# A pooling mixer whose window means are computed by matmuls with band matrices

### What does this kernel compute?

```python
POOL_WINDOWS = (2, 4, 8, 16)

def _pool_mixer(h, w_pool, scale):
    b, l, d = h.shape
    hf = h.astype(F32)
    cs = jnp.concatenate([jnp.zeros((b, 1, d), F32), jnp.cumsum(hf, axis=1)], axis=1)
    t = jnp.arange(l)
    parts = []
    for gi, win in enumerate(POOL_WINDOWS):
        sl = slice(gi * POOL_GW, (gi + 1) * POOL_GW)
        lo = jnp.clip(t - win // 2, 0, l)
        hi = jnp.clip(t + win // 2, 0, l)
        cnt = (hi - lo).astype(F32)[None, :, None]
        csg = cs[:, :, sl]
        parts.append((csg[:, hi] - csg[:, lo]) / cnt - hf[:, :, sl])
    dlt = jnp.stack(parts, axis=2)
    y = jnp.einsum('blgc,gce->blge', dlt, w_pool.astype(F32)).reshape(b, l, d) * scale.astype(F32)
    return y.astype(h.dtype)
```

### Which lines change?

The turning matmuls and the scaling ahead of the means go away in the pooling layer. For each channel tile TensorE multiplies the tile of xhat, as stationary operand, by a band matrix that holds the inverse counts (one matmul of 128 columns, two of 256), and by minus the identity (three of 128 columns), so that turning, mean and negated row come out in two banks. ScalarE applies scale and shift to the mean (two instructions), VectorE adds the scaled negated row (two), and ScalarE and VectorE then make the two pieces (two each), which also take the shift out again. The matrices are plain f32 and are loaded by GpSimd's queue into the buffer of the modulation weights at the end of the block before. The parts of the next weight unit are interleaved, one at a time, on ScalarE and VectorE. The memset of hpad and its buffers are gone.

```diff
-    hpad = place("hpad", [P, KT, POOL_W], at=region_r)
-    pool_tmp = place("pool_tmp", [P, 3, POOL_W], at=region_r + 14 * KB)
-    inv_count = place("inv_count", [P, 4, POOL_OUT], at=region_r + 36 * KB)
+    pool_means = place("pool_means", [P, POOL_MEANS], at=region_m)
+    neg_eye, mean_prompt, mean_sample = pool_means[:, 0:P], pool_means[:, P:P + 4 * TP], pool_means[:, P + 4 * TP:POOL_MEANS]
+    pool_mean = place("pool_mean", [P, 2, T], at=region_r + 12 * KB)
+    pool_diff = place("pool_diff", [P, 2, T], at=region_r + 15 * KB)
+    neg_shift = at_small[:, 48:64].rearrange("p (k c) -> p k c", c=2)
+    POOL_BANKS = ((6, 7), (1, 3))
...
+                        if f == 5 and first:
+                            sp.wait_ge(tr_ready, KT * 3)
...
-        def pool_setup(r):
-
-            pool.dma_start(inv_count[:].rearrange("p g t -> p (g t)"),
-                           inp["inv_count"].to_broadcast([P, 4 * POOL_OUT])).then_inc(count_in, 16)
-            pool.wait_ge(gate_mm, 4 * r + 4)
-            pool.wait_ge(res_dve, 2 * r)
-            pool.memset(hpad[:], 0.0).then_inc(hpad_zero, 1)
+        def load_means():
+
+            pool.wait_ge(*mod_count(MOD_UNITS + 4 * MOD_PER_FFN))
+            pool.dma_start(pool_means[:], inp["pool_means"]).then_inc(means_in, 16)
...
+            if r == 6:
+                load_means()
...
-        def norm(r, to_pad=False):
+        def norm(r):
             for t in range(NT):
                 square(r, t)
             if r == NORMS:
                 return
             gate_rows(r)
+            if r % 3 == 1 and r // 3 == 2:
+                return
...
-            round_unit(following(Unit(ph, 0)))
             layer = ph.index
-            for k in range(KT):
-                act.wait_ge(on_ready, KT * layer + k + 1)
-                act.activation(xT_hi[:, k], scratch[:, k % 4, 0:T], ACT.Copy).then_inc(ohi_ready, 1)
+            r = 3 * layer + 1
+            par, v0 = vec_of(r)
+            nxt = following(Unit(ph, 0))
+            act.wait_ge(scale_ready, r + 1)
+            act.wait_ge(neg_shift_ready, 1)
+            for k in range(KT + 1):
+                if k < KT:
+                    act.wait_ge(tr_ready, KT * layer + k + 1)
+                    if k >= 2:
+                        act.wait_ge(on_ready, KT * layer + k - 1)
+                    for c, (lo, hi) in enumerate(CHANNEL_SPANS):
+                        ins = act.activation(pool_mean[:, k % 2, lo:hi], ps[POOL_BANKS[k % 2][0]][:, lo:hi], ACT.Identity,
+                                             bias=modv[:, par, v0 + k, c:c + 1], scale=scale_col[:, k, c:c + 1])
+                    ins.then_inc(mean_ready, 1)
+                if k:
+                    act.wait_ge(on_ready, KT * layer + k)
+                    for c, (lo, hi) in enumerate(CHANNEL_SPANS):
+                        ins = act.activation(xT_hi[:, k - 1, lo:hi], pool_diff[:, (k - 1) % 2, lo:hi], ACT.Identity, bias=neg_shift[:, k - 1, c:c + 1])
+                    ins.then_inc(ohi_ready, 1)
+                if k in (3, 5, 7):
+                    round_part(nxt, k // 2 - 1)
...
-            dve.wait_ge(count_in, 16)
-
-            def rest(k):
-                dve.wait_ge(ohi_ready, KT * layer + k + 1)
-                dve.tensor_tensor(xT_lo[:, k], scratch[:, k % 4, 0:T], f32(xT_hi[:, k]), ALU.subtract).then_inc(oT_ready, 1)
-
-            for k in range(KT):
-                dve.wait_ge(hpad_ready, k + 1)
-                a, b = pool_tmp[:, 0], pool_tmp[:, 1]
-                steps.settle(dve.tensor_tensor(a[:, 1:POOL_W], hpad[:, k, 0:POOL_W - 1], hpad[:, k, 1:POOL_W], ALU.add))
-                reach = 1
-                for _ in range(k // 2):
-                    lo, hi = 2 * reach, POOL_W - 2 * reach
-                    steps.settle(dve.tensor_tensor(b[:, lo:hi], a[:, lo - reach:hi - reach], a[:, lo + reach:hi + reach], ALU.add))
-                    a, b = b, a
-                    reach *= 2
-                mean = pool_tmp[:, 2, 0:POOL_OUT]
-                steps.settle(dve.tensor_tensor(mean, a[:, POOL_PAD:POOL_PAD + POOL_OUT], inv_count[:, k // 2], ALU.mult))
-                for c, (lo, hi) in enumerate(CHANNEL_SPANS):
-                    gap = POOL_PAD * c
-                    ins = dve.tensor_tensor(scratch[:, k % 4, lo:hi], mean[:, lo + gap:hi + gap],
-                                            hpad[:, k, lo + gap + POOL_PAD:hi + gap + POOL_PAD], ALU.subtract)
-                ins.then_inc(on_ready, 1)
+            r = 3 * layer + 1
+            par, v0 = vec_of(r)
+            nxt = following(Unit(ph, 0))
+            dve.tensor_scalar(neg_shift, modv[:, par, v0:v0 + KT], -1.0, None, ALU.mult).then_inc(neg_shift_ready, 1)
+            dve.wait_ge(neg_shift_ready, 1)
+            for k in range(KT + 1):
+                if k < KT:
+                    dve.wait_ge(mean_ready, k + 1)
+                    if k >= 2:
+                        dve.wait_ge(ohi_ready, KT * layer + k - 1)
+                        dve.wait_ge(oT_ready, oT_base(layer) + k - 1)
+                    for c, (lo, hi) in enumerate(CHANNEL_SPANS):
+                        ins = dve.scalar_tensor_tensor(pool_diff[:, k % 2, lo:hi], ps[POOL_BANKS[k % 2][1]][:, lo:hi], scale_col[:, k, c:c + 1],
+                                                       pool_mean[:, k % 2, lo:hi], ALU.mult, ALU.add)
+                    ins.then_inc(on_ready, 1)
                 if k:
-                    rest(k - 1)
-                if k == KT // 2:
-                    rest_unit(following(Unit(ph, 0)))
-            rest(KT - 1)
+                    dve.wait_ge(ohi_ready, KT * layer + k)
+                    for c, (lo, hi) in enumerate(CHANNEL_SPANS):
+                        ins = dve.scalar_tensor_tensor(xT_lo[:, k - 1, lo:hi], pool_diff[:, (k - 1) % 2, lo:hi], neg_shift[:, k - 1, c:c + 1],
+                                                       f32(xT_hi[:, k - 1, lo:hi]), ALU.add, ALU.subtract)
+                    ins.then_inc(oT_ready, 1)
+                if k in (4, 6, 8):
+                    rest_part(nxt, k // 2 - 2)
...
-            pe.wait_ge(hpad_ready, KT)
+            layer = ph.index
+            r = 3 * layer + 1
             unit = Unit(ph, 0)
-            for g in range(4):
+
+            def means(k):
+                g, (to_mean, to_neg) = k // 2, POOL_BANKS[k % 2]
+                if k >= 2:
+                    pe.wait_ge(on_ready, KT * layer + k - 1)
+                rows_of = [xhat[:, t, k * P:(k + 1) * P] for t in range(NT)]
+                pe.matmul(ps[to_mean][:, 0:TP], rows_of[0], mean_prompt[:, g * TP:(g + 1) * TP], start=True, stop=True)
+                for t in (1, 2):
+                    at = (2 * g + t - 1) * TS
+                    pe.matmul(ps[to_mean][:, TP:T], rows_of[t], mean_sample[:, at:at + TS], start=t == 1, stop=t == 2)
+                for t in range(NT):
+                    ins = pe.matmul(ps[to_neg][:, t * P:(t + 1) * P], rows_of[t], neg_eye, start=True, stop=True)
+                ins.then_inc(tr_ready, 1)
+
+            def group(g):
                 q, side = g // 2, g % 2
                 pe.wait_ge(lo_ready, unit.split_count(q))
-                pe.wait_ge(oT_ready, oT_base(ph.index) + 2 * g + 2)
+                pe.wait_ge(oT_ready, oT_base(layer) + 2 * g + 2)
                 for t in range(NT):
                     tok = slice(t * P, (t + 1) * P)
                     for kk in range(2):
@@ -2144,6 +2171,16 @@
                 if side:
                     ins.then_inc(part_done[q], 1)
 
+            pe.wait_ge(means_in, 16)
+            pe.wait_ge(gate_ready, 4 * r + 4)
+            pe.wait_ge(xhat_ready, NT * (layer + 1))
+            for k in range(KT):
+                means(k)
+                if k in (4, 6):
+                    group(k // 2 - 2)
+            pe.wait_ge(on_ready, KT * (layer + 1))
+            group(2)
+            group(3)
...
+    def window_means(n):
+        out = []
+        for w in POOL_WINDOWS:
             t = np.arange(n)
-            counts[g, lo:lo + n] = 1.0 / (np.clip(t + w // 2, 0, n) - np.clip(t - w // 2, 0, n))
+            lo, hi = np.clip(t - w // 2, 0, n), np.clip(t + w // 2, 0, n)
+            inside = (t[:, None] >= lo[None]) & (t[:, None] < hi[None])
+            out.append(inside / (hi - lo).astype(np.float32)[None])
+        return np.stack(out).astype(np.float32)
+
+    prompt = window_means(TP).transpose(1, 0, 2).reshape(P, 4 * TP)
+    sample = window_means(TS).reshape(4, 2, P, TS).transpose(2, 0, 1, 3).reshape(P, 8 * TS)
+    pool_means = np.concatenate([-np.eye(P, dtype=np.float32), prompt, sample], axis=1)
```

More of the change, by code:

```diff
@@ L77 @@
 CONV_STEPS = (CONV - 1) * len(CONV_PARTS)
-POOL_PAD = max(POOL_WINDOWS) // 2
-POOL_W = POOL_PAD + TP + POOL_PAD + TS + POOL_PAD
-POOL_OUT = POOL_W - 2 * POOL_PAD
+POOL_MEANS = P + 4 * TP + 4 * 2 * TS
 SCRATCH_W = 392
@@ L374, in build @@
     pT_done, pT_copied, ao_done, ao_copied = (sem(s) for s in ("pT_done", "pT_copied", "ao_done", "ao_copied"))
```

(39 more changed lines are left out.)

### Where does the old version spend its time?

How to read it: one execution, slowest core, us unless ns; L and a number is a source line. 1 busy time by engine, 2 the same in 40 slices (tenths; PEclk the granted TensorE clock), 3 DMA queues, 4 the chain that set the end, 5 groups by cost and what they waited for, 6 DMA issues and landing times.

```text
span 3457.2 us, 50496 instructions
## 1 busy us (share of the span) xinstructions
PE 3286.4 (95%) x18172; PEld 3051.4 (88%) x18172; DVE 2546.6 (74%) x4232; ACT 1369.2 (40%) x2437; POOL 310.7 (9%) x359
## 2 busy tenths in 40 slices
PE   7999999989999999879999998799999999999998
PEld 7899898979999998758998997799899988998997
DVE  7788976667887885567887887788778886666444
ACT  2333555243334334354334334333433365534332
POOL 0000104510000001000000001000000010540001
PEclk9999999999999999999999999899999999999999
DMA  6555310034544553213553553255445431013331
GB/s 263 218 202 202 126 69 1 26 146 191 202 165 175 207 212 111 86 49 147 205 225 121 212 212 137 92 202 211 153 194 212 176 114 51 15 48 110 127 127 73
DMA packets 62771, 502.77 MB, mean 145 GB/s; under 512 B 6416, under 2 KB 14608, under 8 KB 16448
## 3 DMA queue, kind: packets, MB, share of 16 engines
q1 hardware_dynamic: 60512, 493.12, 37.0%
q0 software_dynamic: 2144, 8.11, 0.7%
HBM read 496.49 MB, written 4.72 MB: 145 GB/s over the span
## 4 chain that ended last, share of the span: by engine, by line
PE 87%; DVE 6%; POOL 2%; ACT 2%; DMA 1%; issue 1%; SPq 0%; DVEq 0%; POOLq 0%; ACTq 0%
PE bank L1699 76%; PE bank L1887 7%; PE bank L1912 1%; POOL x L650 1%; DMA mod_raw<-mod_w 1%; POOL rstd L638 1%; PE bank L1980 1%; PE bank L1838 1%; DVE mod_junk L421 1%; DVE split_lo L1168 1%; PE bank L1709 1%; DVE at_small L1578 0%; DVE xS_lo L1238 0%; DVE xS_lo L1259 0%; DVE x L1317 0%
## 5 line engine op out<-in xcount | busy, mean ns | idle before, releaser
L1699 PE MATMUL bank<-xS_hi,split_hi 128*128 128x386 f32 (+2 forms) x3344 | 1147.0, 343 | 21.1 <-DVE xS_lo L1238 12.2
L1699 PE MATMUL bank<-xS_lo,split_hi 128*128 128x386 f32 (+2 forms) x3344 | 1136.0, 340 | 0.0
L1699 PE MATMUL bank<-xS_hi,split_lo 128*128 128x386 f32 (+2 forms) x3344 | 1134.6, 339 | 0.0
L1168 DVE TENSOR_TENSOR split_lo<-raw,split_hi 128x1024 fp32r<-128x1024 f32 x644 | 779.3, 1218 | 275.4 <-ACT split_hi L805 275.4
L805 ACT ACTIVATE split_hi<-raw 128x1024 fp32r<-128x1024 f32 x644 | 652.8, 1053 | 478.4 <-DMA raw<-ffn_w 341.3
L421 DVE SCALAR_TENSOR_TENSOR mod_junk<-mod_raw,cond 128x1024 f32<-128x1024 f32 x536 | 655.9, 1224 | 62.7 <-DVE mod_junk L421 35.7
L1699 PEld LDWEIGHTS bank<-xS_hi,split_hi 128*128 128x128 f32 (+1 forms) x3344 | 629.0, 188 | 38.0 <-issue 14.3
L1699 PEld LDWEIGHTS bank<-xS_lo,split_hi 128*128 128x128 f32 (+1 forms) x3344 | 633.2, 189 | 10.2 <-issue 2.0
L1699 PEld LDWEIGHTS bank<-xS_hi,split_lo 128*128 128x128 f32 (+1 forms) x3344 | 630.9, 189 | 1.1
L1699 PE MATMUL bank<-split_hi,hid_hi 128*128 128x512 f32 x1056 | 416.2, 394 | 2.3 <-DVE hid_lo L1293 2.3
L1699 PE MATMUL bank<-split_hi,hid_lo 128*128 128x512 f32 x1056 | 414.5, 393 | 0.0
(11 more groups left out here) (260 smaller groups left out, 3276.7 us busy)
## 6 DMA issues: line engine op xcount, KB each, us to landing
raw<-ffn_w SPq DMA_DIRECT2D x176, 1536.0 KB, 7.6
mod_raw<-mod_w SPq DMA_DIRECT2D x134, 1024.0 KB, 4.8
raw<-a_in_w SPq DMA_DIRECT2D x20, 1536.0 KB, 6.4
raw<-b_in_w SPq DMA_DIRECT2D x8, 1536.0 KB, 6.3
raw<-a_out_w SPq DMA_DIRECT2D x4, 1536.0 KB, 7.6
mod_first<-mod_w SPq DMA_DIRECT2D x5, 1024.0 KB, 21.6
mod_first<-mod_rows SPq DMA_DIRECT2D x5, 1024.0 KB, 23.5
raw<-b_out_w SPq DMA_DIRECT2D x2, 1536.0 KB, 6.2
```

Source lines behind the costliest of these rows:

```text
L1168: dve.tensor_tensor(split_lo[:, unit.slot, q, 0:w], raw[:, unit.slot, q, 0:w], f32(split_hi[:, unit.slot, q, 0:w]), ALU.subtract).then_inc ...
L1699: ins = pe.matmul(out, lhsT, rhs, start=start and i == 0, stop=stop and i == 2)
```

### What were the times without the change?

| | before |
|---|---|
| median of 3 runs | 3460.42 us (3460.22 to 3465.12) |
| profiled execution, its own time | 3458.98 us |
| its span | 3457.2 us |
| busy: PE, DVE, ACT, POOL | 95%, 74%, 40%, 9% |
| 2140 to 2160 us: PE busy, granted clock | 6.75 us of 20, 0.76 |
| 2160 to 2185 us: PE busy, DVE busy, granted clock | 11.36 and 23.68 us of 25, 0.64 |
| 2220 to 2260 us (the block that follows): PE busy, granted clock | 40.00 us of 40, 1.00 |

### What was predicted before the run?

Kernel otherwise bound by TensorE, pooling a serial stretch: 0.75 xhat, 1.5 to first mean, 16.2 ScalarE tiles and rounding, 3 bubbles and clock, 3 ending give 24.5 us for 42.7, saving about 18: 3442 us, 8 in 10 between 3437 and 3449.

### Faster or slower?

New time over old: 0.9965, so close to no change.

The changed kernel takes 3448.11 us (median of 6 runs, 3446.60 to 3450.40), against 3460.32 us before (6 runs, 3458.75 to 3465.12): 12.2 us less, a ratio of 0.9965 with a 95% interval of 0.9955 to 0.9975. The prediction was 3442 us, between 3437 and 3449.

A forecast was written before the change was run, and what follows sets the result against it.

The forecast's parts named there:

- The stage is a serial stretch and what it gains reaches the end: Pooling stage, third xhat to residual, 42.7 us: what it loses or gains reaches the kernel's end almost whole.
- Clearing the padded buffer beside the third xhat had cost 3.2 us: Start of the pooling stage: without the memset, the third xhat takes 0.75 us instead of 3.94, so 3.2 us go.
- Three things leave the path (the clearing, the additions, the barrier of the scaling pass): Pooling stage: memset goes (3.2 us), additions and count multiply leave VectorE, the 6.55 us scaling barrier becomes a pipeline by tile.
- ScalarE takes 1.65 us a tile and VectorE 1.5: Per channel tile in pooling: four instructions on each engine, 1.65 us on ScalarE and about 1.5 on VectorE, just behind.
- A tile of means costs TensorE 0.92 us at full clock, so ScalarE, at 1.65 us a tile, is the pace: Pooling: TensorE's 1024 f32 columns a tile take 0.92 us, 1.85 at half clock; eight ScalarE tiles plus rounding take 16.2.
- The allowance for the clock: Pooling stage: 3 us for bubbles and clock, since TensorE at half clock slightly outlasts ScalarE and four groups add work.
- The way to lose, a late matrix load that starves the next block: GpSimd's queue: late matrices delay weight units, held modulation loads starve the next block; eats 18 us, ends at 3464 us.

### Why was the forecast right in direction and range, and where its sum failed?

**Main cause.** The change takes 12.2 us off (3460.32 to 3448.11 us), and 11.8 of them are in the pooling stage, from the start of the third tile of normalised rows (xhat) to the first residual product, which shrank from 42.65 to 30.81 us. The largest part is the means leaving VectorE for a pipeline on TensorE: with only the padding cleared, the rounding of the next weights interleaved and the table of inverse counts loaded ahead, but the shifted additions still on VectorE behind a whole scaling pass of ScalarE, the stage takes 36.39 us, 5.6 us more than in the changed kernel. In that run VectorE is busy 31.4 of 36.4 us; in the changed kernel 18.6 of 30.8. The remaining 6.3 us come from the companions, added one after the other: clearing only the padding shortened the stage by 2.9 us, interleaving the rounding by 1.6 and loading the table ahead by 1.7. The last two figures have TensorE's clock at the very end of the stage in them. Up to the start of VectorE's last low piece, which comes ahead of that, interleaving brought 3.0 us and the table 0.3: with the rounding interleaved alone, TensorE's last group ran at half clock (4.05 us) and held the residual for 1.3 us, and with the table loaded ahead as well it ran at full clock.

**The stage is a serial stretch and what it gains reaches the end: right.** From the residual to the end of the span it is 1268.4 us before and 1269.0 after, and the stage's 11.8 us stand beside 12.2 of the whole kernel.

**Clearing the padded buffer beside the third xhat had cost 3.2 us: right.** With the padding alone cleared the stage fell by 2.9 us (42.65 to 39.75), and that xhat still took 1.05 us; with no clearing at all it took 0.75 instead of 3.94.

**Three things leave the path (the clearing, the additions, the barrier of the scaling pass): right, but a fourth was left out.** The barrier was real: with the additions still on VectorE and all companions in, VectorE waited 2.4 us for the first high piece behind it. What the barrier and the additions cost one by one was not measured. The interleaved rounding, which the forecast does not name as a gain, brought VectorE's last low piece forward by 3.0 us.

**ScalarE takes 1.65 us a tile and VectorE 1.5: right.** They took 1.7 and 1.5 us (0.91 + 0.79 and 0.74 + 0.75).

**A tile of means costs TensorE 0.92 us at full clock, so ScalarE, at 1.65 us a tile, is the pace: wrong, and the step that failed.** The forecast read a row of the trace before (diagonal products of 512 columns, five of them in 2.31 us) as five matmuls. It is five records, and a plain f32 matmul leaves two: ahead of the stage the source has four such matmuls and the trace eight records. A tile of means is six matmuls, twelve records and 1.76 us at full clock, twice the term, and 3.75 us for the first tile at half clock. Eight tiles and the first two groups of products then fill TensorE from 2146.62 to 2168.43 us, 21.8 us, and it is TensorE that ScalarE waits for (10.6 us in all). With transposes in place of the three products by minus identity, 0.34 us a tile cheaper at full clock, the stage fell by 3.1 us; with all of a tile's products in one pass (fp32r operands) it fell by 3.9 us, although TensorE then ran longer at its half clock.

**What the 6.3 us missing from the gain are made of** (a stage of 30.8 us where the forecast added up 24.5). From xhat to the first mean 4.0 us instead of 1.5, one f32 tile at half clock. From there to the end of ScalarE's last high piece (2150.49 to 2171.68) 21.2 us instead of 16.2 for ScalarE's own work and 3 allowed for bubbles and clock. And from there to the residual 4.85 us instead of 3: VectorE still has the last low piece, the third rest part (1.22 us) and the next norm's vectors and diagonals (2.36 us for the two) ahead of the residual (2176.53), while TensorE is done by 2175.0. The sum priced this last stretch by the last low piece and TensorE's last group, but VectorE's other duties end it. The kernel before had its rest parts behind it by then, and took 3.5 us for the same stretch (2185.24 to 2188.76).

**The allowance for the clock: right in kind.** The granted clock of the stage rose from 0.68 to 0.89, but behind TensorE's wait of 5.3 us for xhat the first tile ran at half clock and so did most of the second (granted 0.50 to 2150.4 us, 0.61 from there to 2153.3). With five extra products in that wait the clock stayed at 1.00 and the stage was 2.5 us shorter. The Trainium skill, TensorE: Matmul & The Clock Gate, What's actually happening, says that the throttled state is the default and that "activity releases the throttle"; the traces agree: 1.00 in the stage where the wait was filled, and 0.50 in the first 3.8 us behind the same wait left empty.

**The way to lose, a late matrix load that starves the next block: it did not happen.** The load was issued at 2116.50 us and landed in 6.3 us, 24 us before the first product, and in the first 20 us of the next block TensorE was busy 15.8 us before and after. The 3464 us given for this case do not follow from its working: eating the 18 us alone ends at 3460.

**The range held because it was wide enough, not because the sum was right.** 3448.11 lies at its upper edge, 0.9 us inside 3437 to 3449; the saving was 12.2 us where 18 were forecast.

### What carries over to other kernels?

Before work is moved to TensorE in plain f32, price a column by a row of the same type and count the matmuls behind that row in the source: here 1.7 ns a column against 0.47 for a one-pass (fp32r) product, 3.6 times as much, and two records per matmul. When a serial stage is turned into a pipeline, sum each engine over the whole stage, its other duties and the half-clock start included; the largest sum is the new pace, and the last engine's leftover duties end it. A turning that needs no arithmetic is cheaper as a transpose: three took 0.33 us, three f32 products by an identity 0.67.

### What did the runs show of the hardware beyond what was expected?

- A plain f32 matmul has two records in the trace; a transpose of f32 has one, and took 0.11 us for 128 columns at full clock where an f32 product took 0.22.
- A VectorE tensor_scalar of 128x1024 took 3.94 us beside a GpSimd memset of 2.84 us, 1.05 us beside three short ones of 0.72 us together, and 0.75 us alone. It grew by 3.2 us beside the long memset and by 0.3 us beside the short ones.
- With lighter products the clock stayed down longer: with one-pass (fp32r) means the granted clock was 0.54 from 2150 to 2160 us though TensorE shows 9.49 of 10 us busy, and the same group of eighteen matmuls took 3.95 us there and 2.15 us in the changed kernel.
- The same group can meet either clock in kernels that differ by little. With the rounding interleaved, TensorE's last group of eighteen ran at half clock and took 4.05 us; with the table loaded ahead as well it ran at full clock and took 2.4 us. That alone is most of the 1.7 us between their stages.
- A wait hides others behind it. While the whole buffer was cleared, VectorE never waited for the table of inverse counts. With the padding alone cleared it waited 3.42 us for it, and once the table was loaded ahead it waited 2.37 us for ScalarE instead, so the table brought its last low piece forward by only 0.3 us.
